# Joining the attention heads: half-tile copies on ScalarE and one GpSimd addition per pair, in place of TensorE products with a placing matrix

## The chip, the cores and the metric

One Trainium2 chip, all 8 cores. Every core runs the same program on its own share of the queries; no core waits for another. The metric is the device time of the slowest core in microseconds (us). In what follows PE is TensorE, ACT ScalarE, DVE VectorE, POOL GpSimd and SP the queue that issues the loads.

## What is computed

A decoder layer: a combined input projection, three groups of heads side by side (a gated mixer, A; stick-breaking attention, B, 8 heads of 64; a pooling mixer, C), a norm per head, an output projection, and a gated MLP. Cut to what matters here:

```
y_b = stick_breaking_attention(q, k, v)            # (S, 8 heads * 64)
y = concatenate([y_a, y_b, y_c])                   # 16 heads of 64
y = rmsnorm(y, mix_norm_g)                         # per head
x = x + y @ w_o
x = x + conv_gated_ffn(rmsnorm(x, norm2_g), ...)   # then a last rmsnorm
```

## The kernel before, in words

Each core owns two blocks of 128 queries with 2 halo tokens each, 260 columns in all (`TOK`). The tensors of a stage lie with features on the 128 partitions and tokens along the free axis. Products are made in split precision: every operand is a high part and a low part (`_hi`, `_lo`), and three products stand for one (`split_products`, lines 219 to 221); the high parts are made by ACT, the low parts by DVE or POOL.

Attention goes over 8 tiles of 256 keys, from the last to the first. A main loop of 60 steps (`for n in range(NU + AV_LAG)`, written once for each engine) takes one unit per step: in the last key tile, one unit of halo queries and then one head per unit. `last_step(n)` counts the steps of that last tile, from 0 to 12. In step s the engines work on different units: PE makes the scores of unit s, turns the weights of unit s-2, and multiplies those of unit s-4 with the values (`multiply_v`, line 1924, result in bank `y_acc`). Head h (0 to 7) is unit 1+h, so its last product falls in step 5+h, and DVE then adds it into `y_sb[:, h]` (`add_y`, line 1468, semaphore `y_added`).

The value operand holds the high and the low part of a head's 64 columns next to each other, so that `y_sb[:, h]` has the product with the high part on partitions 0 to 63 and that with the low part on 64 to 127. The two must be added, and the heads of a pair (2j, 2j+1) must come to lie on the lower and upper half of one tile `y_t[:, 2+j]`. This is the join. The kernel before does it on PE: `join_heads(j)` multiplies `y_sb` of both heads with `comb` (line 2034), a matrix of ones and zeros in plain 32-bit floats that is built at the start by a POOL memset (line 796) and 4 DVE copies (line 1553), and ACT copies the bank to `y_t` (`copy_b`, line 1172). Joins 0 and 1 stand in steps 8 and 9, joins 2 and 3 behind the loop, after `turn_heads(0)`.

What follows on the joined heads, in pairs of tiles called groups (`ORDER`: C first, then A, then B):

- ACT squares a group (`square_y(q)`, lines 1186 and 1187; q = 2 needs joins 0 and 1, q = 3 joins 2 and 3);
- PE sums the squares per head (`sum_heads(q)`, line 2047);
- DVE takes the mean (`head_means`, lines 1583 and 1584) and POOL the power -1/2 (`inverse_heads`, line 912);
- DVE spreads the factors (`spread_heads`, lines 1591 and 1592) and PE transposes them (`turn_heads(g)`, line 2069);
- DVE applies them (`norm_y`, line 1597), ACT makes the high part (`high_y`, line 1201) and DVE the low part (`low_y`, line 1602);
- PE multiplies with the output weights (`output`, lines 219 to 221), whose parts come from a load by SP (line 750), ACT (`high_o`, line 1196) and DVE or POOL (`low_o`, lines 1617 and 967).

The order on every engine is the order of the program text. In the last steps this is, for ACT: gates of the unit, `high_att`, then what is written under its step (`scale_c` in 5, `square_y(0)` and `high_o(0)` in 6, `square_y(1)` and `high_o(1)` in 7, `square_y(2)` in 10, `high_o(2)` and `high_o(3)` in 11 and 12). For PE: scores, first product with the values, turn, then `sum_heads(0)` and `(1)` in steps 7 and 8, joins 0 and 1 in 8 and 9, `sum_heads(2)` in 11; behind the loop `turn_heads(0)`, joins 2 and 3, `turn_heads(1)`, `output(0)` for the first two tiles, `sum_heads(3)`, and the rest of the output products.

Of the kernel before, what the change touches and what calls it, by code (L numbers as in the profile page):

```python
# [17 lines left out]
F32 = mybir.dt.float32  # L18
# [214 lines left out]
def words(shape, dt=F32):  # L233
    n = 1
    for s in shape[1:]:
        n *= s
    return (n * (2 if dt == BF16 else 4) + 31) // 32 * 32


def lay(nc, start, items):  # L240

    out = {}
    for name, shape, dt in items:
        out[name] = place(nc, name, start, shape, dt)
        start += words(shape, dt)
    return out, start
# [11 lines left out]
def memory(nc):  # L258
    persist = [
        ("ident", [P, P], F32), ("key_index", [P, TW], BF16), ("here", [P, TW], BF16), ("halo_here", [HALO_ROWS, TW], BF16),  # L260
        ("ones", [P, 2], F32), ("head_sel", [P, 2], F32), ("comb", [P, 2, P], F32), ("query_at", [P, 2, NT], F32),
        ("u", [P, 2, TOK], F32), ("v", [P, 4, 256], F32), ("p_t", [P, 2, FIRSTW], F32),
# [95 lines left out]
    assert last <= starts(b0, up)[1]  # L358

    t, _ = lay(nc, gate0 - words([P, (NBLK + 1) * 4 * HD]), [("head_spread", [P, NBLK + 1, 4, HD], F32)])  # L360
    m.update(t)
# [20 lines left out]
def build(nc, io):  # L382
    m = memory(nc)
    with ExitStack() as ctx:
        def sem(name):
            return ctx.enter_context(nc.semaphore(name))
# [4 lines left out]
        def bank(name):  # L391
# [10 lines left out]

        table_ready, const_zero, const_ready, comb_ready, carry_ready, index_ready = (
            sem(n) for n in ("table_ready", "const_zero", "const_ready", "comb_ready", "carry_ready", "index_ready"))
        stat_ready = sem("stat_ready")
# [25 lines left out]
        sguw_ready, window_step, window_mean, pooled_done = sem("sguw_ready"), sem("window_step"), sem("window_mean"), sem("pooled_done")  # L431
        sgu_done, sb_done, ya_done, pool_done, yc_done, yb_done, yb_copied = (
            sem(n) for n in ("sgu_done", "sb_done", "ya_done", "pool_done", "yc_done", "yb_done", "yb_copied"))

# [356 lines left out]
        def _(pool):  # L791
# [3 lines left out]
            pool.memset(m["head_sel"][:], 0.0).then_inc(const_zero, 1)  # L795
            pool.memset(m["comb"][:], 0.0).then_inc(const_zero, 1)
            pool.wait_ge(const_zero, 3)
            pool.affine_select(out=ident[:], in_=ident[:], compare_op=ALU.not_equal, fill=1.0, base=0,
# [103 lines left out]
            def clear_pads():  # L902

                pool.wait_ge(job_done, 4 * (NT - 1))
                pool.memset(m["v_pad"][:], 0.0).then_inc(pads_zero, 1)

            def inverse_heads(g):
                cols, w = group_cols(g), 2 * len(GROUPS[g])
                pool.wait_ge(head_mean, 2 * g + 2)
                if g == 0:  # L910
                    pool.wait_ge(stat_ready, 1)
                pool.tensor_tensor(m["y_stat"][:, 1, :, cols], m["y_stat"][:, 0, :, cols], m["minus_half"][:, 0:3 * w].rearrange("p (b c) -> p b c", b=NBLK + 1), ALU.pow).then_inc(head_pow, 1)
# [27 lines left out]
            for n in range(NU + AV_LAG):  # L940
                J = job_before(n)
                if J is not None and k_job(J):
                    low_k(J)
                if n < NU:
                    weigh(n)
                if n + 2 < NU:
                    bring_carry(n + 2)
                X, s = x_step(n)
                for Y, q in x_quarters(n):
                    low_x(Y, q)  # L950
                if X is not None and s == mean_step(X):
                    inverse_rms(X)
                if n == 2:
                    subtract_token()
                if n == 5:
                    pool.wait_ge(v_mean, 1)
                    pool.tensor_tensor(m["v_stat"][:, 2], m["v_stat"][:, 1], m["minus_half"][:, 0:16], ALU.pow).then_inc(v_pow, 1)
                if n == FIRST[1] + 3:
                    clear_pads()
                if n == FIRST[1] + 2:  # L960

                    pool.wait_ge(mix_loaded, 32)
                    pool.affine_select(out=m["sgu_w"][:], in_=m["sgu_w"][:], compare_op=ALU.is_ge, fill=0.0, base=0,
                                       pattern=[[0, 4], [1, P]], channel_multiplier=-1).then_inc(sguw_ready, 1)
# [4 lines left out]

            for g in range(len(GROUPS)):  # L970
                inverse_heads(g)
            for dc in POOL_WO:
# [34 lines left out]
        def _(act):  # L1007
# [161 lines left out]

            def copy_b(j):  # L1170
                act.wait_ge(yb_done, j + 1)
                act.activation(m["y_t"][:, 2 + j], proj[j % 2][:, 0:TOK], ACT.Copy).then_inc(yb_copied, 1)

# [29 lines left out]
            for n in range(NU + AV_LAG):  # L1203
# [10 lines left out]
                step = last_step(n)  # L1214
                if step in (9, 10):
                    copy_b(step - 9)
                if TURN_LAG <= n < NU + TURN_LAG:
# [17 lines left out]
                if step in (6, 7):  # L1235
                    high_o(step - 6)
                if step == 10:
                    act.wait_ge(yb_copied, 2)
                    square_y(2)
                if step in (11, 12):  # L1240
                    high_o(step - 9)
            copy_b(2)
            high_y(0)
            high_y(1)
            copy_b(3)
            act.wait_ge(yb_copied, 4)
            square_y(3)
# [86 lines left out]
        def _(dve):  # L1334
# [211 lines left out]
            mean_rms(X_PREV)  # L1546
            dve.wait_ge(const_ready, 5)
            dve.wait_ge(const_zero, 3)
            for half in range(2):
                rs = slice(half * HD, (half + 1) * HD)  # L1550
                for e in range(2):

                    dve.tensor_copy(m["comb"][rs, e, e * HD:(e + 1) * HD], ident[rs, rs]).then_inc(comb_ready, 1)
            take("v", 1)
# [244 lines left out]
        def _(pe):  # L1799
# [223 lines left out]

            def join_heads(j):

                pe.wait_ge(y_added, sum_index(0, 2 * j + 1) + 1)
                if j < 2:
                    pe.wait_ge(ya_done, j + 1)
                else:
                    pe.wait_ge(yb_copied, j - 1)  # L2030
                if j == 0:
                    pe.wait_ge(comb_ready, 4)
                for e in range(2):
                    mm = pe.matmul(proj[j % 2][:, 0:TOK], m["comb"][:, e], m["y_sb"][:, 2 * j + e], start=e == 0, stop=e == 1)
                mm.then_inc(yb_done, 1)

            def sum_heads(q):
# [12 lines left out]
            def turn_heads(g):  # L2050
# [7 lines left out]
                for at in GROUPS[g]:  # L2058
                    bank, i = factor_bank(at), at - GROUPS[g].start
                    cs = slice(2 * i, 2 * i + 2)  # L2060
                    if at == 4:
                        pe.wait_ge(yb_copied, 4)
                        pe.wait_ge(y_added, len(SUMS))
# [26 lines left out]
            for n in range(NU + AV_LAG):  # L2090
# [229 lines left out]
```

## Time and profile before

| | us |
|---|---|
| median of 2 runs | 567.68 (567.5 to 567.86) |
| the profiled execution | 569.99 |
| its slowest core, from first to last instruction (core 0) | 568.3 |
| its fastest core (core 2) | 561.3 |
| busy in core 0: PE, DVE, ACT, POOL | 548.6, 390.9, 314.7, 285.2 |
| mean granted clock of PE: core 0, core 2 | 0.986, 0.999 |

The profiled execution took 1.7 us more than its slowest core's span. A granted clock of 1 is 2.4 GHz, of 0.5 is 1.2 GHz. Times inside a core are counted from that core's first instruction.

### The profile page before, as it was taken

To read this page: it belongs to the slowest core of one execution; us is meant where nothing else is said; L and a number is where in the kernel's file an instruction comes from. 1 tells how busy PE (TensorE), PEld (TensorE's weight loads), DVE (VectorE), ACT (ScalarE), POOL (GpSimd) and SP (SyncE) were. 2 spreads that over 40 slices of the span, in tenths; PEclk is the share of its full clock that TensorE was granted. 3 is DMA by queue.
4 is the path that set the end of the run, shared out by engine and by line. 5 is a ranking of instruction groups with operands and counts; after the bars stand their busy time and mean duration, and the time that the engine had idled before them with its cause. 6 is when DMAs were issued, how large, how long until landed. Compare 5 with 4: busy or idle time off the path is not lost.

```text
span 568.3 us, 10579 instructions; the slowest of 8 cores (561.3 to 568.3 us)
## 1 busy us (share of the span) xinstructions
PE 548.6 (97%) x3858; PEld 510.0 (90%) x3858; DVE 390.9 (69%) x669; ACT 314.7 (55%) x596; POOL 285.2 (50%) x305
## 2 busy tenths in 40 slices
PE   7999999999999999999999999998999999999995
PEld 7898899999999899998998979997999999988884
DVE  2979968695766798667678965756767777765512
ACT  5776575354544565554455753546766677544401
POOL 5633578351414366483544443754988988700000
PEclk9999999999999999999999968999999999999999
DMA  8986835253443516123034131952766656127601
GB/s 230 334 272 168 226 131 132 92 112 107 98 126 75 148 45 144 53 68 104 22 91 143 45 110 55 312 172 100 241 218 204 219 187 200 63 110 225 219 3 74
DMA packets 35459, 80.68 MB, mean 142 GB/s; under 512 B 6480, under 2 KB 15056, under 8 KB 35280
## 3 DMA queue, kind: packets, MB, share of 16 engines
q1 hardware_dynamic: 35408, 80.01, 46.9%
q8 instruction: 31, 0.51, 0.4%
q14 instruction: 20, 0.16, 0.1%
HBM read 68.97 MB, written 1.05 MB: 123 GB/s over the span
## 4 chain that ended last, share of the span: by engine, by line
PE 73%; DVE 11%; issue 5%; ACT 4%; DMA 3%; POOL 2%; SPq 1%; DVEq 0%; POOLq 0%; ACTq 0%
PE proj L219 11%; PE proj L221 11%; PE proj L220 11%; PE turned L219 4%; PE turned L220 4%; PE turned L221 4%; PE z L219 3%; PE z L221 3%; PE z L220 3%; PE z L1884 3%; PE turned L1905 3%; PE y_acc L1924 2%; DMA w_raw<-in_w_first 2%; PE y_acc L1921 1%; DVE x_lo L1709 1%
## 5 line engine op out<-in xcount | busy, mean ns | idle before, releaser
L987 POOL TENSOR_TENSOR up_lo<-up_raw,up_hi 128x1024 fp32r<-128x1024 f32 x28 | 67.2, 2411 | 21.7 <-ACT up_hi L1260 21.2
L219 PE MATMUL proj<-x_hi,wk_hi 128*128 128x256 f32 x256 | 74.4, 291 | 0.9 <-DVE wk_lo L1346 0.8
L220 PE MATMUL proj<-x_lo,wk_hi 128*128 128x256 f32 x256 | 72.4, 283 | 0.0
L221 PE MATMUL proj<-x_hi,wk_lo 128*128 128x256 f32 x256 | 72.4, 283 | 0.0
L857 POOL COPY carry<-keep 128x2 f32<-128x2 f32 (+1 forms) x56 | 10.8, 192 | 94.4 <-DVE keep L1422 52.5
L219 PE MATMUL proj<-wv_hi,x_hi 128*128 128x512 f32 x128 | 52.3, 408 | 0.0
L219 PEld LDWEIGHTS proj<-x_hi,wk_hi 128*128 128x128 f32 x256 | 48.8, 191 | 1.4 <-DVE wk_lo L1346 1.1
L221 PE MATMUL proj<-wv_hi,x_lo 128*128 128x512 f32 x128 | 50.1, 391 | 0.0
L220 PE MATMUL proj<-wv_lo,x_hi 128*128 128x512 f32 x128 | 50.0, 391 | 0.0
L220 PEld LDWEIGHTS proj<-x_lo,wk_hi 128*128 128x128 f32 x256 | 48.9, 191 | 0.0
L221 PEld LDWEIGHTS proj<-x_hi,wk_lo 128*128 128x128 f32 x256 | 48.8, 191 | 0.0
L813 POOL TENSOR_TENSOR x_lo<-x_raw,x_hi 128x512 fp32r<-128x512 f32 x30 | 39.2, 1312 | 17.5 <-ACT x_hi L1038 17.5
L1441 DVE TENSOR_TENSOR att<-turned,att 128x512 fp32r<-128x512 f32 x48 | 32.3, 674 | 14.4 <-ACT att L1110 14.4
L863 POOL TENSOR_TENSOR gate<-keep,gate 128x512 f32<-128x512 f32 (+1 forms) x36 | 41.1, 1142 | 0.0
L1099 ACT ACTIVATE gate<-z 128x512 f32<-128x512 f32 (+1 forms) x36 | 20.6, 571 | 36.1 <-PE z L1884 33.8
L219 PE MATMUL z<-x_hi,up_hi 128*128 128x260 f32 x128 | 36.6, 286 | 3.5 <-POOL up_lo L987 1.4
L220 PE MATMUL z<-x_lo,up_hi 128*128 128x260 f32 x128 | 36.1, 282 | 0.0
L221 PE MATMUL z<-x_hi,up_lo 128*128 128x260 f32 x128 | 36.1, 282 | 0.0
L1004 POOL TENSOR_TENSOR x_stat<-x_stat,minus_half 128x1 f32<-128x1 f32 x2 | 1.1, 560 | 68.0 <-DVE x_stat L1766 68.0
L839 POOL TENSOR_TENSOR k_lo<-k_raw,k_hi 128x512 fp32r<-128x512 f32 x16 | 22.4, 1400 | 24.0 <-ACT k_hi L1066 24.0
L1468 DVE TENSOR_TENSOR y_sb<-y_sb,y_acc 128x260 f32<-128x260 f32 x56 | 23.3, 416 | 15.8 <-PE y_acc L1924 13.1
L987 POOL TENSOR_TENSOR up_lo<-up_raw_more,up_hi 128x1024 fp32r<-128x1024 f32 x12 | 31.0, 2590 | 4.6 <-ACT up_hi L1260 4.6
(375 smaller groups left out, 1901.7 us busy)
## 6 DMA issues: line engine op xcount, KB each, us to landing
up_raw<-in_w_up SPq DMA_DIRECT2D x30, 512.0 KB, 4.5
wd_raw<-in_w_down SPq DMA_DIRECT2D x22, 512.0 KB, 4.6
x_raw<-in_x_tiles SPq DMA_DIRECT2D x28, 256.0 KB, 3.8
x_tok<-in_x_tokens SPq DMA_DIRECT2D x14, 512.0 KB, 3.7
up_raw_more<-in_w_up SPq DMA_DIRECT2D x14, 512.0 KB, 4.7
w_raw<-in_w_first SPq DMA_DIRECT2D x11, 512.0 KB, 9.0
k_t<-k_hi SPq DMA_DIRECT2D x32, 128.0 KB, 2.4
k_t<-k_lo SPq DMA_DIRECT2D x32, 128.0 KB, 2.4
```

The costliest lines, as they stand in the source:

```text
L219: pe.matmul(out, sh, mh, start=first and i == 0, stop=False)
L220: pe.matmul(out, sh, ml, start=False, stop=False)
L221: mm = pe.matmul(out, sl, mh, start=False, stop=last and i == n - 1)
L813: pool.tensor_tensor(x_low(X)[:, ks, 0:w], x_raw(X, q), x_high(X)[:, ks, 0:w].bitcast(F32), ALU.subtract).then_inc(xlo_done, 1)
L839: pool.tensor_tensor(low[:], k_raw(e)[:], high[:].bitcast(F32), ALU.subtract).then_inc(k_split, 1)
L863: pool.tensor_tensor(g, m["keep"][0:r, n % RING, 0:w, 1:TW + 1], g, ALU.mult).then_inc(weighted, 1)
L987: pool.tensor_tensor(m["up_lo"][:, i % 4], up_raw(i).rearrange("p (k f) -> p k f", k=KD), m["up_hi"][:, i % 4].bitcast(F32), ALU.subtract) ...
L1099: act.activation(m["gate"][0:r, n % RING, 0:w], zz, ACT.Sigmoid).then_inc(gate_done, 1)
L1441: dve.tensor_tensor(att_columns(r, 1, own), turned[r % 2][:].rearrange("p (c t) -> p c t", t=P), att_columns(r, 0, own).bitcast(F32), ALU. ...
L1468: dve.tensor_tensor(y_h, y_h, y_acc[:, 0:TOK], ALU.add).then_inc(y_added, 1)
L1884: mm = pe.matmul(out, m["q_t"][:, h, a, own], k_t[T % 2][:, h], start=a == 0, stop=a == 1)
L1905: mm = pe.transpose(bank[:, (2 * c + x) * P:(2 * c + x + 1) * P], gate[:, x, keys], ident[:])
```

## The change

The join leaves PE. `comb`, its making, the semaphore `comb_ready`, `join_heads` and `copy_b` go. ACT instead moves half tiles of 64 partitions by 260 columns from one partition half to the other (`shift_y(h)`, one copy for an even head, two for an odd one), and POOL adds two tiles of 128x260 once per pair (`join_y(j)`). `shift_y(h)` stands in step 5+h on ACT, joins 0, 1 and 2 in steps 7, 9 and 11 on POOL, join 3 behind the loop; `inverse_heads(0)` and `(1)` move on POOL from behind the loop into steps 9 and 10. `y_shift` lies over a tile of the first stages that is no longer used.

```diff
-            pool.memset(m["comb"][:], 0.0).then_inc(const_zero, 1)
...
+            def join_y(j):
+
+                if j == 0:
+                    pool.wait_ge(job_done, NJOBS)
+                pool.wait_ge(y_shifted, 3 * j + 3)
+                pool.tensor_tensor(m["y_t"][:, 2 + j], m["y_sb"][:, 2 * j], m["y_shift"][:, j], ALU.add).then_inc(yb_done, 1)
...
+                step = last_step(n)
+                if step in (7, 9, 11):
+                    join_y((step - 7) // 2)
+                if step in (9, 10):
+                    inverse_heads(step - 9)
...
-            for g in range(len(GROUPS)):
-                inverse_heads(g)
+            join_y(3)
+            inverse_heads(2)
+            inverse_heads(3)
...
-            def copy_b(j):
-                act.wait_ge(yb_done, j + 1)
-                act.activation(m["y_t"][:, 2 + j], proj[j % 2][:, 0:TOK], ACT.Copy).then_inc(yb_copied, 1)
+            def shift_y(h):
+
+                act.wait_ge(y_added, sum_index(0, h) + 1)
+                here, there = slice(h % 2 * HD, h % 2 * HD + HD), slice((1 - h % 2) * HD, (2 - h % 2) * HD)
+                act.activation(m["y_shift"][here, h // 2], m["y_sb"][there, h], ACT.Copy).then_inc(y_shifted, 1)
+                if h % 2:
+                    act.wait_ge(y_shifted, 3 * (h // 2) + 1)
+                    act.activation(m["y_sb"][here, h - 1], m["y_sb"][here, h], ACT.Copy).then_inc(y_shifted, 1)
...
                 if step in (6, 7):
                     high_o(step - 6)
+                if step is not None and step >= 5:
+                    shift_y(step - 5)
                 if step == 10:
-                    act.wait_ge(yb_copied, 2)
+                    act.wait_ge(yb_done, 2)
                     square_y(2)
                 if step in (11, 12):
                     high_o(step - 9)
-            copy_b(2)
             high_y(0)
             high_y(1)
-            copy_b(3)
-            act.wait_ge(yb_copied, 4)
+            act.wait_ge(yb_done, 4)
             square_y(3)
...
-                    dve.tensor_copy(m["comb"][rs, e, e * HD:(e + 1) * HD], ident[rs, rs]).then_inc(comb_ready, 1)
...
-            def join_heads(j):
...
                     if at == 4:
-                        pe.wait_ge(yb_copied, 4)
+                        pe.wait_ge(sb_done, 2)
...
-                if step in (8, 9):
-                    join_heads(step - 8)
...
             turn_heads(0)
-            join_heads(2)
-            join_heads(3)
             turn_heads(1)
```

## Rows read from the trace of the kernel before

**Rows 1.** View of cores: span, mean granted PE clock
```profile
core 0: 568.3 us, clock 0.986
...
core 2: 561.3 us, clock 0.999
...
core 4: 566.7 us, clock 0.988
```

**Rows 2.** Tile `y_acc` on cores 0, 2, 4: count, ns min/median/max, first to last start
```profile
L2069 PE MATMUL y_acc<-ident,head_spread x6: 220/270/328, 345.7 to 350.5; 128*128 128x128 f32 x4, 4*128 4x4 f32 x2
...
L2069 PE MATMUL y_acc<-ident,head_spread x6: 220/272/328, 339.7 to 344.5; 128*128 128x128 f32 x4, 4*128 4x4 f32 x2
...
L2069 PE MATMUL y_acc<-ident,head_spread x6: 220/270/328, 344.2 to 349.0; 128*128 128x128 f32 x4, 4*128 4x4 f32 x2
```

**Rows 3.** Windows: length, busy PE PEld DVE ACT POOL, clock, DMA; last row core 2
```profile
326.00:328.00 2.00, 1.10 (x9) 0.89 (x9) 1.98 (x4) 1.00 (x5) 2.00 (x2) 1.00 0.00 0
...
330.00:332.00 2.00, 2.00 (x11) 1.45 (x11) 1.19 (x5) 0.93 (x1) 1.36 (x2) 0.63 0.03 12
332.00:334.00 2.00, 2.00 (x6) 1.52 (x6) 1.83 (x4) 0.35 (x2) 1.41 (x1) 0.50 0.00 0
...
342.00:344.00 2.00, 2.00 (x11) 2.00 (x11) 0.28 (x2) 0.00 (x0) 2.00 (x1) 0.50 0.36 98
...
326.00:328.00 2.00, 1.09 (x10) 0.89 (x9) 1.99 (x4) 1.11 (x4) 2.00 (x1) 1.00 0.00 0
```

**Rows 4.** Timeline of PE, core 2: start, length, line, tiles, idle before and releaser
```profile
327.76 0.71 PE L1924 MATMUL y_acc<-att,v_t 128*128 128x260 f32 x4 [0.91 <-DVE y_sb L1468]
328.31 1.34 PE L2047 MATMUL misc<-head_sel,y_sq 128*128 128x2 f32 x12
...
331.15 2.02 PE L2034 MATMUL proj<-y_sb,comb 128*128 128x260 f32 x8
...
333.99 0.39 PE L219 MATMUL z<-y_hi,wo_hi 128*128 128x260 f32 x1
```

**Rows 5.** Timeline of ACT, core 2, and line 1269 grouped
```profile
314.04 0.63 ACT L1100 ACTIVATE z<-z 128x512 f32<-128x512 f32 x1
...
327.59 0.62 ACT L1187 ACTIVATE y_sq<-y_t 128x512 f32<-128x512 f32 x1
...
L1269 ACT ACTIVATE x_sq<-x x8: 403/404/407, 354.5 to 369.5; 128x260 f32<-128x260 f32 x8
```

**Rows 6.** Timeline of DVE, core 2
```profile
314.70 0.75 DVE L1424 TENSOR_TENSOR_SCAN keep<-z,keep,here 128x256 f32<-128x256 f32 x1
...
327.21 0.41 DVE L1468 TENSOR_TENSOR y_sb<-y_sb,y_acc 128x260 f32<-128x260 f32 x1
...
330.37 0.42 DVE L1468 TENSOR_TENSOR y_sb<-y_sb,y_acc 128x260 f32<-128x260 f32 x1 [0.91 <-PE y_acc L1924]
...
331.93 0.27 DVE L1592 COPY head_spread<-y_stat 4x256 f32<-4x256 f32 x1
...
333.27 0.87 DVE L1602 SCALAR_TENSOR_TENSOR y_lo<-y_t,g_mix,y_hi 128x260 fp32r<-128x260 f32 x2
```

**Rows 7.** POOL timeline, core 2; lines 983 (POOL) and 1617 (DVE) grouped, core 0
```profile
324.70 1.19 POOL L863 TENSOR_TENSOR gate<-keep,gate 128x512 f32<-128x512 f32 x1
...
L983 POOL TENSOR_TENSOR x_sum<-x_sum,x_sq x6: 742/750/1547, 360.8 to 368.6; 128x260 f32<-128x260 f32 x6
...
L1617 DVE TENSOR_TENSOR wo_lo<-wo_raw,wo_hi x6: 1202/1212/1833, 321.2 to 354.3; 128x1024 fp32r<-128x1024 f32 x6
```

**Rows 8.** Tile `comb`, core 0; line 2034 on core 4; PE timeline, core 0
```profile
L2034 PE MATMUL proj<-y_sb,comb x16: 382/564/802, 322.7 to 334.8; 128*128 128x260 f32 x16
L1553 DVE COPY comb<-ident x4: 180/188/193, 70.1 to 70.5; 64x64 f32<-64x64 f32 x4
...
L2034 PE MATMUL proj<-y_sb,comb x16: 382/564/802, 324.0 to 336.9; 128*128 128x260 f32 x16
...
336.84 0.59 PE L219 MATMUL z<-y_hi,wo_hi 128*128 128x260 f32 x1
```

More of the change, by code:

```diff
@@ L260, in memory @@
         ("ident", [P, P], F32), ("key_index", [P, TW], BF16), ("here", [P, TW], BF16), ("halo_here", [HALO_ROWS, TW], BF16),
-        ("ones", [P, 2], F32), ("head_sel", [P, 2], F32), ("comb", [P, 2, P], F32), ("query_at", [P, 2, NT], F32),
+        ("ones", [P, 2], F32), ("head_sel", [P, 2], F32), ("query_at", [P, 2, NT], F32),
         ("u", [P, 2, TOK], F32), ("v", [P, 4, 256], F32), ("p_t", [P, 2, FIRSTW], F32),
@@ L358, in memory @@
     assert last <= starts(b0, up)[1]
+    t, _ = lay(nc, pre["x_tok"], [("y_shift", [P, NHB // 2, TOK], F32)])
+    m.update(t)
     t, _ = lay(nc, gate0 - words([P, (NBLK + 1) * 4 * HD]), [("head_spread", [P, NBLK + 1, 4, HD], F32)])
@@ L401, in build @@
         xr_loaded, w0_loaded = sems("xr_loaded", XQ), sem("w0_loaded")
-        table_ready, const_zero, const_ready, comb_ready, carry_ready, index_ready = (
-            sem(n) for n in ("table_ready", "const_zero", "const_ready", "comb_ready", "carry_ready", "index_ready"))
+        table_ready, const_zero, const_ready, carry_ready, index_ready = (
+            sem(n) for n in ("table_ready", "const_zero", "const_ready", "carry_ready", "index_ready"))
         stat_ready = sem("stat_ready")
@@ L431, in build @@
         sguw_ready, window_step, window_mean, pooled_done = sem("sguw_ready"), sem("window_step"), sem("window_mean"), sem("pooled_done")
-        sgu_done, sb_done, ya_done, pool_done, yc_done, yb_done, yb_copied = (
-            sem(n) for n in ("sgu_done", "sb_done", "ya_done", "pool_done", "yc_done", "yb_done", "yb_copied"))
+        sgu_done, sb_done, ya_done, pool_done, yc_done, y_shifted, yb_done = (
+            sem(n) for n in ("sgu_done", "sb_done", "ya_done", "pool_done", "yc_done", "y_shifted", "yb_done"))
         ysq_done, head_sums, head_mean, head_pow, head_spread_done, head_bc, y_normed, y_high, y_split = (
@@ L795, in _ @@
             pool.memset(m["head_sel"][:], 0.0).then_inc(const_zero, 1)
-            pool.memset(m["comb"][:], 0.0).then_inc(const_zero, 1)
-            pool.wait_ge(const_zero, 3)
+            pool.wait_ge(const_zero, 2)
             pool.affine_select(out=ident[:], in_=ident[:], compare_op=ALU.not_equal, fill=1.0, base=0,
@@ L1214, in _ @@
                 step = last_step(n)
-                if step in (9, 10):
-                    copy_b(step - 9)
                 if TURN_LAG <= n < NU + TURN_LAG:
@@ L1546, in _ @@
             mean_rms(X_PREV)
[L1547 to L1551, printed above, removed]
-                    dve.tensor_copy(m["comb"][rs, e, e * HD:(e + 1) * HD], ident[rs, rs]).then_inc(comb_ready, 1)
             take("v", 1)
@@ L2022, in gate_products @@
                     mm.then_inc(sgu_done, 1)
-            def join_heads(j):
[L2026 to L2035, printed above, removed]
             def sum_heads(q):
```

## The prediction, made before the change was run

> **What bounds the kernel now.** I read the view of cores first, because the metric is the slowest core. The spans differ by 7 us although all cores run the same program, and the longer ones have the lower mean clock [rows 1]. Then I looked for the place of that difference. The transposes of the third group of factors (`turn_heads(2)`) start at 345.7 us on core 0, at 339.7 on core 2 and at 344.2 on core 4 [rows 2]. Span minus that start is 222.6, 221.6 and 222.5 us [rows 1, 2]: behind this point all cores need the same to 1 us, so nearly the whole spread is made just where the joins stand. What decides the metric is therefore when the slowest core reaches `turn_heads(2)`; about 222 us of PE-bound work follow, which the change does not touch.
>
> The windows say why core 0 comes 6 us later than core 2. In 326 to 328 us PE is busy 1.10 of 2 us on core 0 and 1.09 on core 2. On core 0 the granted clock then falls to 0.63 in 330 to 332 and stands at 0.50 (1.2 GHz) through 342 to 344; core 2 has a mean of 0.999 over its span [rows 1, 3]. With like work in front, one core falls and the other does not. On core 0 at half clock PE still works all the time, so there the loss is products at double length.
>
> At full clock (core 2) the last steps are a chain over all engines. PE waits 0.91 us for the addition of head 5 on DVE before the product of head 6 [rows 4]; DVE waits 0.91 us for the product of head 7 [rows 6]. Joins 2 and 3 take 331.15 to 333.17, and the first output product starts at 333.99 [rows 4], just as DVE delivers the low part of `y_t` from 333.27 on [rows 6]. So the joins there lie beside a DVE chain that ends at nearly the same time.
>
> **The change, part by part.**
>
> *The making of `comb`.* Four DVE copies of 0.19 us and a memset, near 70 us and at the start [rows 8]. PE is not released by them in that stretch; I cost them at nothing. If they were on the path, 0.8 us would be the most.
>
> *PE's joins.* 16 records leave PE, 8 in front of the loop's end and 8 behind it. The last 8 are 2.02 us at full clock [rows 4]; at half clock their records reach 0.802 instead of 0.382 us [rows 8], so about 4 us. Joins 0 and 1 lie in front of PE's wait of 0.91 us, which only grows: nothing gained. Joins 2 and 3 could give 0 to 2.0 us at full clock, and up to 4 at half clock, if whatever comes next were ready.
>
> *`shift_y(0)` in step 5.* One more ACT instruction ahead of the gates of the next unit. The nearest row is an SBUF to SBUF activation of 128x260, 0.40 us [rows 5]; a copy on 64 partitions streams the same 260 columns, so I take 0.35 to 0.40. It lies on the path: ACT's gate ends at 314.67 and DVE's scan starts at 314.70 [rows 5, 6], and DVE then works without a gap into step 10. +0.35 us (bounds 0 and 0.40).
>
> *`join_y(1)` on POOL.* The nearest row for one addition is 0.75 us (1.55 at most) [rows 7]. POOL comes free at 325.89 [rows 7], 326.24 after the delay above, just as DVE starts `low_o(1)`, which reads two SBUF tiles. Such an operation takes 1.20 us, but 1.83 us where POOL's gate product ran beside it [rows 7]. So the addition can hold DVE for up to 0.63 us; I take 0.5, as its end lies 0.56 us behind DVE's start. DVE's addition of head 5, queued behind it, comes that much later. Bounds 0 and 0.63.
>
> On this point the Trainium skill, "SBUF — State Buffer", section "SBUF: two separate sides", says that VectorE with two SBUF inputs and GpSimd take one port pair as "an exclusive lock, not a bandwidth split". By that rule DVE waits for all that is left of the addition, by a sharing rule it would only slow down in part; the 1.83 us row is on the side of the lock, and it speaks against moving work to POOL at this place.
>
> *`shift_y(5)` ahead of `square_y(2)`.* This is the largest term. The squares of group 2 ended at 328.21 [rows 5], and PE took `sum_heads(2)` at 328.31 with no wait [rows 4]. Now ACT first waits for the addition of head 5, done at 327.62 [rows 6] plus 0.35 plus 0.5 = 328.5, then makes two copies (0.7 us) and the squares (0.7 us): 329.95. So `sum_heads(2)` starts at 330.0, 1.65 us later. Behind it in PE's queue stands the product of head 7, and for that wait the addition, `head_means(2)`, `norm_y(0)` and `spread_heads(1)` on DVE, then PE's `turn_heads(1)`, and on ACT `shift_y(7)`, `high_o(3)` and `high_y(0)`. Everything from 330.37 [rows 6] moves by 1.65.
>
> *What the gone joins give back.* `spread_heads(1)`, which ended at 332.20 [rows 6], ends at 333.85. PE's `turn_heads(1)` stood behind the joins until 333.17 and could start there; now it waits for the spread until 333.9, so of the 2.0 us nothing is left. The low part that frees the output products comes 1.65 us later than 333.27 [rows 6], and the first of these starts near 335.5 instead of 333.99. At full clock the sum is 0.35 + 0.5 + 0.8 = +1.65, less 0.15 for PE's small slack: +1.5 us (bounds +0.4 and +2.0). The SP queue waits for joins only before its fifth load of `w_up`, long past; its loads of `w_o` move with DVE's low parts.
>
> *The same at half clock (core 0).* Here the joins cost about 4 us on PE's own path, and the first output product stood at 336.84 [rows 8]. New: `sum_heads(2)` at 328.3 + 1.65 = 330.0, by core 2's time for it [rows 4]; it and head 7's product take 2.06 us at full clock (328.31 to 330.37) [rows 4, 6], estimated 3.3 at half; from the addition of head 7 to the first output product core 2 needs 3.62 us (330.37 to 333.99) [rows 4, 6], mostly DVE and ACT, 4.1 with a slower PE. That is 337.4, and I take +0.7 us (bounds 0 and +1.3). So even there the 4 us are eaten by the later chain.
>
> *The clock.* PE loses 16 of its fullest records between 322.7 and 334.8 us [rows 8], in the stretch where it was already busy only 1.10 of 2 us [rows 3], and it gets new waits: behind head 3, behind head 4, 0.7 us more ahead of `sum_heads(2)`, and ahead of `turn_heads(1)` and the output. On core 0 the clock fell after such a half-empty stretch and came back only after the output products had run without a break [rows 3, 8]. I therefore expect all cores to go to 1.2 GHz there, at least as early as core 0, and none to recover during joins that no longer exist. The Trainium skill, "TensorE: Matmul & The Clock Gate", section "What's actually happening", puts it so: "the default state is throttled, and activity releases the throttle". By that sentence taking dense products out costs clock.
>
> **The sum.** On the profile's own time: core 0 keeps its half-clock stretch and gets +0.7. But core 4 comes to the joins 1.3 us later than core 0 (324.0 against 322.7) [rows 8]; with the same stretch it is the slowest: 568.3 + 0.7 + 1.3 = 570.3 us of span, and with the 1.7 us around the span 572.0. The profiled execution, 569.99, lies 2.3 us above the median of the runs, 567.68, so in these the slowest core had less of the slow clock. From the median the sum is 567.7 + 1.5 = 569.2 with no more slow clock than before. Between the two I take 570.8.
>
> **The rivals.**
>
> 1. *Clock as before, only the longer chain.* For it: in four windows core 2 kept the full clock after 1.09 of 2 us busy [rows 3]. Against it: PE gets emptier still. Time: 569.2 us (568.2 to 569.7).
> 2. *Faster: PE is the path.* ACT's copies hide in waits and the squares of group 2 are not late. Then joins 2 and 3 come off: 567.7 - 1.9 = 565.8 us, and 564 if on a slow-clock core all 4 us count. For it: on core 0 PE has no gap from 328 on [rows 3]. Against it: `shift_y(5)` stands in program order ahead of `square_y(2)` and needs head 5. It decides if `sum_heads(2)` starts less than 0.5 us later than now.
> 3. *No change,* the chain's delay and PE's gain cancel: 567.7 us.
>
> **How the numbers follow.** Forecast (slow clock on all cores and the longer chain, 569.6 to 572.8): 0.58. Rival 1: 0.20. Rival 2: 0.14. Rival 3: 0.08. The time is that of the forecast, 570.8. The range 567.4 to 572.8 takes in the first, second and fourth case and leaves out rival 2 and a tail, under 0.2. Faster or slower by over 2% (11 us, about what a measurement of this kernel can tell from no change) is beyond every case: 0.01 each, within 2% 0.98.
>
> **What would show it.** The windows of all cores from 322 to 346: clock 0.50 on all of them. On ACT, `square_y(2)` directly behind two copies of line `shift_y`, ending near 330 instead of 328.2. `low_o(1)` on DVE near 1.7 us. PE idle ahead of `sum_heads(2)` and ahead of `turn_heads(1)`. `turn_heads(2)` of the slowest core past 347. I am wrong if `sum_heads(2)` is not late, if cores keep 2.4 GHz through 326 to 340, or if the ACT copies take far from 0.4 us.

## The result, and the profile after

The changed kernel is slower: time after over time before is 1.008, with a 95% interval from 1.0058 to 1.0102, so about 4.5 us of 568. The medians in the table hold some executions in which half the chip was slowed for a long stretch whatever the kernel; the ratio leaves these out, and the medians of the others are 568.3 before and 572.7 after (573.0 without one execution that isn't among the 13), a rise of 4.4 to 4.7 us.

| | before | after |
|---|---|---|
| median of all runs, us | 568.49 of 10 | 574.02 of 13 |
| profiled execution, us | 569.99 | 571.86 |
| span of the slowest core, us | 568.3 | 570.1 |
| mean span of the eight cores, us | 564.0 | 569.4 |
| PE busy on the slowest core, us | 548.6 | 547.1 |
| mean granted clock, lowest and highest core | 0.986, 0.999 | 0.975, 0.981 |

The view of cores of the kernel after answers to [rows 1]:

```profile
core 0: 569.3 us, clock 0.979
core 1: 570.1 us, clock 0.975
...
core 6: 568.8 us, clock 0.981
```

Before, the spans lay 7 us apart and core 2 kept its clock. Now they lie within 1.3 us, and all eight have a lower clock than the worst core's before (0.986). The slowest core lost only 1.8 us, but the mean core 5.4. The two profiled executions stand only 1.9 us apart because the one of before is 1.7 us above that median of 568.3, and the one of after, the fastest of its kernel, about 1 us below its own. The other executions show the same shift of the clock: in 63 executions of the kernel before that the ratios below rest on, 82% of the cores had a mean clock of 0.99 or more; in ten of the kernel after, no core had (0.973 to 0.984).

The transposes of the third group (`turn_heads(2)`) answer to [rows 2]; their lines on core 0 and on core 1 after:

```profile
L2066 PE MATMUL y_acc<-ident,head_spread x6: 220/272/328, 347.6 to 352.4; 128*128 128x128 f32 x4, 4*128 4x4 f32 x2
...
L2066 PE MATMUL y_acc<-ident,head_spread x6: 220/270/328, 348.4 to 353.2; 128*128 128x128 f32 x4, 4*128 4x4 f32 x2
```

From there to the end core 1 needs 570.1 - 348.4 = 221.7 us, no more than the 221.6 to 222.6 of [rows 1, 2]. So the whole loss is made ahead of this point. To compare cores I need a start as well, because they come to the last unit at slightly different times. I take the first of the gate products; here core 2 of before, and core 1 of after:

```profile
L2021 PE MATMUL proj<-sgu_w,v_pad x32: 170/263/356, 313.5 to 317.0; 128*128 128x2 f32 x16, 128*128 128x128 f32 x16
```

```profile
L2031 PE MATMUL proj<-sgu_w,v_pad x32: 170/263/356, 314.9 to 318.5; 128*128 128x2 f32 x16, 128*128 128x128 f32 x16
```

Below, **D** is the start of `turn_heads(2)` minus this start, so it is the length of the stretch in which the joins stand. Before, D was 26.2 to 26.6 us on the four cores at full clock (339.7 - 313.5 = 26.2 on core 2), 27.8 on one whose clock was low for about 3 us, 29.3 on two with about 7 us, and 32.1 on core 0 with about 14. After, it is 33.3 to 34.2 on all eight (348.4 - 314.9 = 33.5 on core 1); the mean of the cores went from 28.0 to 33.7.

Windows, columns as in [rows 3]; first one of core 0 before, then those of core 1 after:

```profile
324.00:326.00 2.00, 1.78 (x12) 1.34 (x11) 2.00 (x6) 1.29 (x4) 1.30 (x3) 1.00 0.75 256
```

```profile
324.00:326.00 2.00, 1.27 (x13) 1.18 (x13) 2.00 (x4) 1.93 (x6) 1.34 (x1) 1.00 0.14 29
326.00:328.00 2.00, 1.04 (x6) 0.67 (x5) 2.00 (x7) 1.27 (x4) 1.55 (x3) 0.50 0.60 234
...
330.00:332.00 2.00, 1.20 (x4) 0.93 (x4) 1.39 (x3) 1.93 (x5) 2.00 (x2) 0.50 0.72 213
...
336.00:338.00 2.00, 0.87 (x4) 0.45 (x3) 1.55 (x5) 1.95 (x4) 1.13 (x2) 0.50 0.00 0
...
344.00:346.00 2.00, 2.00 (x12) 2.00 (x11) 1.52 (x3) 0.00 (x0) 1.89 (x1) 0.50 0.25 102
346.00:348.00 2.00, 2.00 (x16) 2.00 (x16) 0.00 (x0) 0.00 (x0) 0.00 (x0) 0.88 0.74 262
```

The granted clock is 0.50 (1.2 GHz) from 326 to 346, about 20 us, where core 0 before had it low from 330.5 to 344.2 [rows 3]. It fell 4.5 us sooner, after a stretch in which PE was busy 1.27 of 2 us instead of 1.78, and PE has holes while it is low: 1.20 and 0.87 of 2 us busy at half speed. The other seven cores fell between 324.9 and 326.8 and rose between 345.4 and 347.3.

PE's timeline on core 1 after, to be held against [rows 4] (core 1 runs 1.4 us behind core 2 of before at the gate products):

```profile
328.58 1.05 PE L1915 MATMUL turned<-ident,gate 128*128 128x128 f32 x4
330.03 1.20 PE L1934 MATMUL y_acc<-att,v_t 128*128 128x260 f32 x4 [0.40 <-DVE y_sb L1485]
332.07 2.20 PE L2044 MATMUL misc<-head_sel,y_sq 128*128 128x2 f32 x12 [0.83 <-ACT y_sq L1206]
...
338.16 1.70 PE L2066 MATMUL turned<-ident,head_spread 128*128 128x128 f32 x6 [1.28 <-DVE head_spread L1602]
339.78 0.59 PE L219 MATMUL z<-y_hi,wo_hi 128*128 128x260 f32 x1
```

PE now idles 0.83 us ahead of `sum_heads(2)`, where it had no wait, and 1.28 us ahead of `turn_heads(1)`, where the joins stood. Why the squares are late stands in ACT's timeline of the same core, which answers to [rows 5]:

```profile
329.67 0.22 ACT L1123 ACTIVATE att<-att_halo 128x16 fp32r<-128x16 f32 x1 [1.79 <-PE turned L1915]
...
330.40 0.42 ACT L1188 ACTIVATE y_shift<-y_sb 64x260 f32<-64x260 f32 x1
330.84 0.42 ACT L1191 ACTIVATE y_sb<-y_sb 64x260 f32<-64x260 f32 x1
...
331.40 0.62 ACT L1206 ACTIVATE y_sq<-y_t 128x512 f32<-128x512 f32 x1
```

The squares stand directly behind the two copies of `shift_y(5)`, and the copies behind the attention copies, which waited 1.79 us for PE's transposes at half clock (the line of 328.58). DVE on the same core, to [rows 6, 7]:

```profile
316.58 0.75 DVE L1441 TENSOR_TENSOR_SCAN keep<-z,keep,here 128x256 f32<-128x256 f32 x1 [0.45 <-ACT z L1114]
...
327.99 1.56 DVE L1627 TENSOR_TENSOR wo_lo<-wo_raw,wo_hi 128x1024 fp32r<-128x1024 f32 x1
329.48 0.41 DVE L1485 TENSOR_TENSOR y_sb<-y_sb,y_acc 128x260 f32<-128x260 f32 x1
...
335.47 0.43 DVE L1485 TENSOR_TENSOR y_sb<-y_sb,y_acc 128x260 f32<-128x260 f32 x1 [3.12 <-PE y_acc L1934]
```

Here `low_o(1)` takes 1.56 us instead of 1.20, and DVE then stands 3.12 us for PE's product of head 7. Last, POOL's additions of the first two pairs on the same core:

```profile
323.62 1.72 POOL L913 TENSOR_TENSOR y_t<-y_sb,y_shift 128x260 f32<-128x260 f32 x1
...
327.73 0.74 POOL L913 TENSOR_TENSOR y_t<-y_sb,y_shift 128x260 f32<-128x260 f32 x1
```

### The profile page after: what moved, and what is told of

The parts are those of the page before. It is cut to its first block, busy times and chain, and to the rows that moved or that the text cites. A ratio compares the mean times of both kernels' runs of the same rounds, so it can differ in the third digit from the quotient of the medians.

```text
span 570.1 us, 10550 instructions; the slowest of 8 cores (568.8 to 570.1 us)
## 1 busy us (share of the span) xinstructions
PE 547.1 (96%) x3842; PEld 509.5 (89%) x3842; DVE 390.0 (68%) x665; ACT 318.2 (56%) x604; POOL 287.8 (50%) x308
## 4 chain that ended last, share of the span: by engine, by line
PE 77%; DVE 7%; issue 5%; ACT 4%; POOL 3%; DMA 2%; SPq 1%; DVEq 0%; POOLq 0%; ACTq 0%
PE proj L219 11%; PE proj L221 11%; PE proj L220 11%; PE turned L219 5%; PE turned L220 5%; PE turned L221 5%; PE z L219 4%; PE z L221 4%; PE z L220 4%; PE z L1894 3%; PE turned L1915 3%; PE y_acc L1934 2%; DMA w_raw<-in_w_first 2%; PE y_acc L1931 1%; DVE wv_lo L1363 1%
## 5 line engine op out<-in xcount | busy, mean ns | idle before, releaser
L1277 ACT ACTIVATE up_hi<-up_raw 128x1024 fp32r<-128x1024 f32 x30 | 31.5, 1053 | 4.4 <-PE turned L221 3.2
```

What stands on the lines that cost most here:

```text
L1277: act.activation(m["up_hi"][:, i % 4], up_raw(i).rearrange("p (k f) -> p k f", k=KD), ACT.Copy).then_inc(wu_high, 1)
```

## The experiments

Two causes lie on top of each other: a longer chain over ACT, DVE and PE, and more time at half clock. The theory is the forecast's, both. Its rivals are that the chain alone does it, or the clock alone. "Fell" counts the cores whose clock went to 0.50 in this stretch, early ahead of 328 us, late behind 330.5; the column and D are read from one profiled execution of each kernel, the ratio from several, and it is to the kernel before.

| kernel | ratio [95%] | fell | D, us |
|---|---|---|---|
| before | 1 | 4 of 8 | 26.2 to 32.1 |
| after | 1.008 [1.0058, 1.0102] | 8, early | 33.3 to 34.2 |
| e1_after_fill | 1.0061 [1.0028, 1.0094] | 8, late | 29.6 to 31.2 |
| e2_after_order | 1.0055 [1.003, 1.0079] | 8, early | 32.1 to 33.8 |
| e3_before_fill | 0.9946 [0.9913, 0.9978] | 1 | 26.2 to 28.1 |
| e4_before_copies | 1.0059 [1.0028, 1.0089] | 8 | 29.4 to 34.9 |
| e5_thin_joins | 1.0062 [1.0035, 1.0088] | 8, 7 early | 30.6 to 33.2 |
| e6_after_fill_waits | 1.0085 [1.0055, 1.0115] | 6, late | 28.5 to 33.0 |
| e7_order_fill_waits | 1.0042 [1.0002, 1.0083] | 8, late | 29.6 to 31.5 |
| e8_before_fill3 | 0.9965 [0.9947, 0.9982] | 0 | 26.7 to 26.9 |
| e9_thin_01 | 1.0035 [1.0006, 1.0063] | 8, mostly early | 28.8 to 31.4 |
| e10_thin_23 | 1.0029 [1.0003, 1.0056] | 8, middle | 29.7 to 31.2 |
| e11_before_fill_again | 0.9951 [0.9927, 0.9975] | 0 | 26.2 to 27.0 |
| e12_fill_pool_part | 0.9991 [0.9962, 1.0019] | 4 | 27.7 to 30.7 |

**e1_after_fill.** The changed kernel with products of the joins' kind given back to PE; they go to a PSUM bank that nobody reads.

```diff
+            def fill(count):
+
+                pe.wait_ge(u_gelu, 1)
+                pe.wait_ge(sb_done, 2)
+                for _ in range(count):
+                    pe.matmul(proj[0][:, 0:TOK], ident[:], m["u"][:, 0], start=True, stop=True)
...
+                if step in (8, 9):
+                    fill(2)
                 if step == 11:
                     sum_heads(2)
             turn_heads(0)
+            fill(4)
             turn_heads(1)
```

> The changed kernel, with plain 32-bit products of 128x260 put back on PE at the places of the four joins (2 each behind the sums of steps 8 and 9, 4 behind turn_heads(0)), writing to a bank that nobody reads; the output is unchanged. Theory 1 (the loss is mostly the clock: without these products all cores fall to 1.2 GHz from about 326 us and stay there for 20 us): the half-clock stretch is absent on some cores and shorter on the others, PE has more work, and yet the kernel is faster than the changed one: 568.5 to 570.5 us, ratio to before 1.000 to 1.004. Theory 2 (the loss is the longer chain over ACT, DVE and POOL): the products are added work, the kernel stays at 572 to 575 us, ratio 1.007 to 1.012.

Measured: 1.0061, between the ranges of the two theories, so the ratio decides nothing. The trace does: all cores still fell, but only at 331 to 335, and for 3 to 7 us instead of 20, and the mean D dropped from 33.7 to 30.9 although PE had more work. So work on PE does move the clock, but this filler costs too. PE on core 2:

```profile
336.88 3.83 PE L2039 MATMUL proj<-u,ident 128*128 128x260 f32 x8
```

At half clock the last four products take 3.83 us right in the chain, as the old joins did.

**e2_after_order.** The changed kernel with the squares ahead of the copies on ACT.

```diff
-                if step is not None and step >= 5:
-                    shift_y(step - 5)
                 if step == 10:
                     act.wait_ge(yb_done, 2)
                     square_y(2)
+                if step is not None and 5 <= step < 12:
+                    shift_y(step - 5)
```

> The changed kernel with three ACT items reordered: square_y(2) ahead of shift_y(5) in step 10, and high_o(3) ahead of shift_y(7); nothing else. Theory 1 (clock): the sums of group 2 start about 1 us earlier, but the half-clock stretch of about 20 us stays on all cores and its end depends on the output products: 570.5 to 572.5 us, ratio 1.004 to 1.008, under half of the loss back. Theory 2 (chain): 568.5 to 570 us, ratio 1.000 to 1.003, nearly all of the loss back, with the same slow stretch.

Measured: 1.0055, D 33.0 on the mean of the cores against 33.7 after. The order that I took for the largest term is worth 0.7 us, and seven of eight cores keep their slow stretch of about 20 us (core 6 has 17). The ratio's interval overlaps that of the change. PE on core 1:

```profile
330.55 2.04 PE L2045 MATMUL misc<-head_sel,y_sq 128*128 128x2 f32 x12
...
336.78 1.70 PE L2067 MATMUL turned<-ident,head_spread 128*128 128x128 f32 x6 [1.59 <-DVE head_spread L1603]
```

The sums of group 2 now start without a wait, and PE waits 1.59 us instead of 1.28 for the spread behind them.

**e3_before_fill.** The kernel before with two unused products (`fill` as above) in PE's wait of step 10.

```diff
+                if step == 10:
+                    pe.wait_ge(yb_copied, 1)
+                    fill(2)
```

> The kernel before with two extra plain 32-bit products of 128x260 (1.04 us at full clock) behind the turn of step 10, in the 0.91 us in which PE waits for head 5; they write to a bank that nobody reads. Theory 1 (clock): the wait is filled, fewer cores fall to 1.2 GHz and for a shorter time, and more work makes the kernel faster: 565 to 567.5 us, ratio 0.993 to 0.999; span of a core that stays at 2.4 GHz 561.5 to 563. Theory 2 (chain): 0 to 0.5 us slower, 568.5 to 569 us.

Measured: 0.9946, faster than the kernel before. Cores, and PE on core 1:

```profile
core 1: 561.8 us, clock 0.999
...
core 3: 565.3 us, clock 0.991
...
core 7: 563.2 us, clock 0.996
```

```profile
327.01 1.04 PE L2042 MATMUL proj<-u,ident 128*128 128x260 f32 x4
328.08 0.71 PE L1924 MATMUL y_acc<-att,v_t 128*128 128x260 f32 x4
```

The filler lies where PE waited 0.91 us for the addition of head 5 [rows 4], and the product of head 6 now follows without a wait. Seven of eight cores keep 2.4 GHz in this stretch; core 3 alone falls, for about 3 us, and is the slowest. More work on PE made the kernel faster, which no chain of waits can explain.

**e4_before_copies.** The kernel before with ACT's twelve copies added, the joins still on PE. For an odd head the second copy goes to `y_shift` too, so that nothing reads what they write.

```diff
+                act.wait_ge(y_added, sum_index(0, h) + 1)
+                here, there = slice(h % 2 * HD, h % 2 * HD + HD), slice((1 - h % 2) * HD, (2 - h % 2) * HD)
+                act.activation(m["y_shift"][here, h // 2], m["y_sb"][there, h], ACT.Copy).then_inc(y_shifted, 1)
...
+                if step is not None and step >= 5:
+                    shift_y(step - 5)
```

> The kernel before, joins still on PE, with the 12 half-tile copies of the change added on ACT at their places, to a tile that nobody reads. This is the ACT part of the change alone; POOL and PE do what they did. Theory 1: the squares of group 2 are about 1.2 us late (head 5 first), PE's clock is somewhat worse than before because of that wait but the joins' products are there: 569.5 to 571 us, ratio 1.002 to 1.005. Theory 2 (chain only, the copies carry the whole loss): 572 to 574 us, ratio 1.007 or more.

Measured: 1.0059, between the two ranges expected, and all eight cores fell. Compared at the same length of slow stretch, D rose by 1.5 us: 29.3 to 30.8 at about 7 us, 27.8 to 29.4 at about 3, 32.1 to 33.6 at about 14. So the copies on ACT alone lengthen the chain, and they also cost clock on the four cores that had kept it; that this comes through the new holes on PE is likely, but no run here separates it.

**e5_thin_joins.** The kernel before with the joins' products cut from 260 to 2 columns; every instruction, wait and copy stays. The kernel leaves out the join of the other 258 columns, so what follows works on old values.

```diff
-                    mm = pe.matmul(proj[j % 2][:, 0:TOK], m["comb"][:, e], m["y_sb"][:, 2 * j + e], start=e == 0, stop=e == 1)
+                    mm = pe.matmul(proj[j % 2][:, 0:2], m["comb"][:, e], m["y_sb"][:, 2 * j + e, 0:2], start=e == 0, stop=e == 1)
```

> The kernel before with the joins' products cut from 260 columns to 2; every instruction, wait and copy stays at its place. So the join is left out but for 2 columns (the rest of y_t holds old values of the bank); nothing else changes. Theory 1 (clock): PE has up to 4 us less to do and no chain is longer, and still the half-clock stretch starts earlier, near 326 us, on all cores and lasts longer: 569 to 571.5 us, ratio 1.002 to 1.006. Theory 2 (PE's joins are on the path, the clock follows other things): 2 us or more faster, 566 us, ratio 0.996 or less.

Measured: 1.0062, slower, though all that was done is to take work away. Cores 2 and 7, and windows of core 7:

```profile
core 2: 571.5 us, clock 0.974
...
core 7: 567.5 us, clock 0.981
```

```profile
322.00:324.00 2.00, 1.80 (x17) 1.71 (x16) 2.00 (x5) 0.60 (x2) 0.00 (x0) 1.00 0.28 84
324.00:326.00 2.00, 1.14 (x8) 1.08 (x7) 2.00 (x7) 0.98 (x3) 1.86 (x3) 0.63 0.45 178
326.00:328.00 2.00, 1.99 (x10) 1.62 (x9) 1.19 (x2) 0.63 (x3) 2.00 (x2) 0.50 0.13 23
...
342.00:344.00 2.00, 2.00 (x11) 2.00 (x11) 0.25 (x2) 0.00 (x0) 2.00 (x1) 0.50 0.63 193
```

The clock falls between 324 and 326, as after the change, and stays low. On core 3 it fell at 324.4:

```profile
323.98 0.86 PE L1924 MATMUL y_acc<-att,v_t 128*128 128x260 f32 x4 [0.20 <-DVE y_sb L1468]
```

```profile
324.00:326.00 2.00, 2.00 (x12) 2.00 (x12) 2.00 (x6) 0.47 (x3) 0.80 (x2) 0.60 0.69 246
```

The 0.20 us are PE's only wait in the 12 us ahead of the fall, while core 2 of the kernel before kept its clock through one of 0.91 us [rows 4]. The old values reach PE only with the sums of group 2, later than the fall. So neither waits nor these values can be the cause here; the thinner products are. The clock can thus lose 0.62% by itself, net of what PE is spared. That isn't the clock's share in the change's 0.80%: the intervals are as wide as the difference, and the parts need not add up. That the chain alone does it is refuted.

**e6_after_fill_waits.** As e1, but with the filler spread over the waits:

```diff
+                if step in (8, 9, 10):
+                    fill(2)
                 if step == 11:
+                    fill(1)
                     sum_heads(2)
             turn_heads(0)
+            fill(2)
             turn_heads(1)
```

> The changed kernel in its own order, with plain 32-bit products of 128x260 in PE's waits: 2 in each of steps 8, 9 and 10, 1 ahead of the sums of step 11, 2 between turn_heads(0) and turn_heads(1); they write to a bank that nobody reads. Theory 1 and 2 together (clock and chain both cost): full clock on most cores, and the price of the chain alone stays, start of turn_heads(2) 1.5 to 2.5 us later than on a core of the kernel before at full clock: 567 to 569 us, ratio 0.997 to 1.002. Clock alone: ratio 0.993 to 0.996, as the kernel before with its wait filled. Chain alone: 1.008 or more.

Measured: 1.0085, no gain as a whole; this is the range that I had given to the chain alone. But the filler didn't do what it was for: six cores still fell, so the ratio can't tell the theories apart. Cores 2 and 7 kept the clock, and these show the chain alone. Core 7:

```profile
core 7: 563.5 us, clock 0.998
```

```profile
L2031 PE MATMUL proj<-sgu_w,v_pad x32: 170/263/356, 313.3 to 316.8; 128*128 128x2 f32 x16, 128*128 128x128 f32 x16
...
L2073 PE MATMUL y_acc<-ident,head_spread x6: 220/270/328, 341.8 to 346.6; 128*128 128x128 f32 x4, 4*128 4x4 f32 x2
```

```profile
329.95 1.39 PE L2051 MATMUL misc<-head_sel,y_sq 128*128 128x2 f32 x12 [0.40 <-ACT y_sq L1206]
```

D is 341.8 - 313.3 = 28.5 against 26.2 before, and 29.2 on core 2: the chain costs 2.3 to 3.0 us at full clock. Little of it can be the filler's: from step 9 on, PE still waits for another engine behind each group of filler. That the clock alone does it is refuted as well. What is left to the clock after the change is about 33.7 - 28.5 or 33.7 - 29.2, some 4.5 to 5 us.

**e7_order_fill_waits.** The edits of e6 and e2 together.

> The last kernel with the ACT order of e2 (square_y(2) ahead of shift_y(5), high_o(3) ahead of shift_y(7)). If both causes add up, the chain's price falls by about 1 us and the clock is held: 565 to 567 us, ratio 0.993 to 0.998, which is equal to or better than the kernel before with its wait filled (0.9946). If the order does not matter once the clock is held, it equals the last one.

Measured: 1.0042, far from the 0.993 to 0.998 expected if both causes were removed, since all cores fell; its interval overlaps that of e6 and rests on two executions. At like slow stretches D is 30.1 against 30.1 in e6 and 31.3 against 31.5, so the order gives at most 0.2 us here; the difference between the two ratios remains unsettled.

**e8_before_fill3.** As e3, with one more unused product behind `sum_heads(2)`.

```diff
                 if step == 11:
                     sum_heads(2)
+                    fill(1)
```

> The kernel before with 2 extra products behind the turn of step 10 (as e3) and 1 more behind the sums of step 11, where PE has no wait. If the cores that still fell in e3 now stay at 2.4 GHz, the slowest core gains up to 3 us for a price of 0.4 us: ratio 0.990 to 0.995. If not, it is 0.4 us slower than e3: 0.995 to 0.997.

Measured: 0.9965. No core fell and D is 26.7 to 26.9 everywhere, yet the hoped for 0.990 to 0.995 did not come: the product lies in the chain and costs most cores about 0.4 us. Two are enough.

**e9_thin_01, e10_thin_23.** As e5, with only joins 0 and 1, or only 2 and 3, cut to two columns.

```diff
+                cols = slice(0, 2 if j < 2 else TOK)
...
+                    mm = pe.matmul(proj[j % 2][:, cols], m["comb"][:, e], m["y_sb"][:, 2 * j + e, cols], start=e == 0, stop=e == 1)
```

> As e5, but only joins 0 and 1 (steps 8 and 9) are cut from 260 columns to 2; joins 2 and 3 keep theirs. Left out: the join of heads 0 to 3 but for 2 columns. If the emptied steps 8 to 10 let the clock fall, the half-clock stretch begins at 324 to 327 us as in e5, and joins 2 and 3 at half clock may end it earlier: turn_heads(2) 29 to 33 us behind the gate products (26.2 at full clock, about 33 in e5), ratio 1.003 to 1.007. If joins 2 and 3 matter more, the clock falls no earlier than in the kernel before (330 us), ratio 0.999 to 1.002.

> As e5, but only joins 2 and 3 (behind the loop) are cut to 2 columns; joins 0 and 1 keep theirs. Left out: the join of heads 4 to 7 but for 2 columns. If these products were what ended the slow stretch, it begins near 330 us as before, on more than 4 of 8 cores, and lasts 10 us or more on each: turn_heads(2) 30 to 32 us behind the gate products, ratio 1.001 to 1.005. If they only cost time, the kernel is 1 to 2 us faster: ratio 0.996 to 0.998.

Measured: 1.0035 and 1.0029. Without joins 0 and 1 most cores fell at 324 to 327 and came back at 336 to 340; without joins 2 and 3 they fell at 329.5 to 334 and came back at 342 to 345. Each pair keeps the clock up in its own place, and joins 2 and 3, once the clock has fallen, also bring it back sooner. The two add up to 0.64%, near e5's 0.62%, though each has an interval of 0.3% to either side. These kernels leave out the joins of heads 0 to 3 and of heads 4 to 7, but for 2 columns.

**e11_before_fill_again.** The kernel of e3 once more, with more rounds.

> The kernel of e3 once more, for its interval (0.9946, 0.9913 to 0.9978): clock 0.995 or more on all cores but one or two, ratio 0.993 to 0.997. If e3 was a lucky draw of the clock, the ratio comes out within 0.2% of 1.

Measured: 0.9951, interval 0.9927 to 0.9975; no core fell in this stretch. Two of its cores:

```profile
core 0: 561.3 us, clock 0.995
...
core 4: 561.1 us, clock 0.999
```

**e12_fill_pool_part.** The kernel of e3 with POOL's part of the change alone: four additions at the change's places, into a tile that nobody reads, and the two moved powers.

```diff
+                pool.tensor_tensor(m["y_shift"][:, j], m["y_sb"][:, 2 * j], m["y_sb"][:, 2 * j + 1], ALU.add).then_inc(y_shifted, 1)
...
+                step = last_step(n)
+                if step in (7, 9, 11):
+                    join_y((step - 7) // 2)
+                if step in (9, 10):
+                    inverse_heads(step - 9)
...
+            join_y(3)
+            inverse_heads(2)
+            inverse_heads(3)
```

> The kernel of e3 (the one before with PE's wait in step 10 filled, which holds the clock) plus the POOL part of the change alone: four additions of 128x260 at their places, into a tile that nobody reads, and inverse_heads(0) and (1) behind them in steps 9 and 10. ACT and PE do what they did. If the shared-port wait of DVE costs what the prediction took, low_o(1) on DVE takes 1.5 to 1.8 us instead of 1.2 and turn_heads(2) comes 0.4 to 0.8 us later than in e3 (26.2 us behind the gate products), 26.6 to 27.0: ratio 0.995 to 0.998. If POOL's part costs nothing, 26.2 and the ratio of e3.

Measured: 0.9991 where e3 and e11 had 0.9946 and 0.9951, and where 0.995 to 0.998 was expected. The four cores at full clock have D 27.7 to 27.8 instead of the expected 26.6 to 27.0; that is 1.3 us above the mean of such cores in e3 and e11 (26.4) and 1.5 above the lowest. The other four fell. DVE and then POOL on core 1, one of the former:

```profile
326.29 1.59 DVE L1632 TENSOR_TENSOR wo_lo<-wo_raw,wo_hi 128x1024 fp32r<-128x1024 f32 x1
...
330.06 0.43 DVE L1606 COPY head_spread<-y_stat 128x512 f32<-128x512 f32 x1 [0.52 <-POOL y_stat L921]
...
332.30 0.95 DVE L1606 COPY head_spread<-y_stat 128x512 f32<-128x512 f32 x1
333.17 0.81 DVE L1607 COPY head_spread<-y_stat 4x256 f32<-4x256 f32 x1
```

```profile
326.76 5.50 POOL L921 TENSOR_TENSOR y_stat<-y_stat,minus_half 128x12 f32<-128x12 f32 x2
332.23 1.61 POOL L914 TENSOR_TENSOR y_shift<-y_sb 128x260 f32<-128x260 f32 x2
```

DVE pays three times: 0.39 us on `low_o(1)`, 0.52 us of waiting for POOL's powers, which begin later and take longer (5.50 us for two, 4.51 before), and 0.95 and 0.81 instead of 0.43 and 0.27 us on the two copies of `spread_heads(1)` beside two additions.

## Why the prediction was right in direction and wrong in size

The forecast was 570.8 us, 3.1 above the median of before, with a range up to 572.8. Measured is a rise of 0.8%, 4.5 us, and a median of all executions of 574.0, outside the range; the median of those that the ratio rests on, 572.7 to 573.0, is at its very edge. So the range ended too low, by little. The forecast's case came true and the rivals did not: it was not the clock of before, nor faster, nor unchanged. What failed are the sizes of two terms, +1.5 at full clock and +0.7 at half clock, and the choice of a value between the two sums. Step by step:

- *Where it is decided.* Right: 221.7 us follow `turn_heads(2)` as before.
- *Making of `comb`, 0.* Its removal showed nowhere: the gate products of the eight cores start at 313.5 to 315.0 after, and at 313.5 to 315.1 before.
- *`shift_y(0)`, +0.35.* Right in kind, and a little over its bound of 0.40. The scan starts at 316.58; with the 1.4 us between the cores taken off it is 315.2 against 314.70 [rows 6], some 0.4 to 0.5. The copy takes 0.42 us on 64 partitions, hardly other than the 0.40 for 128 [rows 5].
- *`join_y(1)` on POOL, +0.5.* `low_o(1)` became 0.36 us longer, within the bounds. But the step took only this one collision. As e12 shows, POOL's part is worth 1.3 to 1.5 us by itself at full clock. Here the step failed: it did not follow the later additions and the moved powers on POOL to what DVE does beside them.
- *`shift_y(5)` ahead of `square_y(2)`, +1.65.* The place was right (0.83 us idle ahead of the sums), and at full clock the sums came at 329.95 on core 7 of e6, where 330.0 was forecast. After the change it was 332.07 on core 1, or 330.67 with the 1.4 us taken off, 2.4 us late, since the half clock also delays PE's transposes that ACT waits for. But the instruction order isn't the price: with the order turned, e2 gave back only 0.7 us, as PE then waits longer for the spread, and e7 next to nothing.
- *Nothing left of the joins' 2 to 4 us.* Right: PE waits 1.28 us for the spread where they stood.
- *Full clock, +1.5.* This term failed. Measured are 2.3 and 3.0 us on the two cores of e6 that kept it, above the bound of 2.0. ACT's part (e4) is 1.5 us, POOL's part (e12) 1.3 to 1.5; of the latter the sum had 0.5.
- *Half clock on core 0, +0.7.* This term failed. Core 0 lost 1.9 us (347.6 against 345.7 [rows 2]), above the bound of 1.3. Its PE after the change:

```profile
330.21 2.20 PE L2044 MATMUL misc<-head_sel,y_sq 128*128 128x2 f32 x12 [0.40 <-ACT y_sq L1206]
...
337.92 0.58 PE L219 MATMUL z<-y_hi,wo_hi 128*128 128x260 f32 x1
```

The sums were forecast at 330.0 and the first output product at 337.4; it came at 337.92, 1.1 us later than before (336.84 [rows 8]). There my sum ended. The way from there to `turn_heads(2)` it put at no change, and that took 9.7 us instead of 8.9, since the clock came back at 347.1 us instead of 344.2 (its mean was 0.71 in 346 to 348, and 0.95 in 344 to 346 before). I had let core 0 keep its own stretch of about 14 us, and it became about 20.
- *The late core, +1.3.* Only 0.8 on core 1 (348.4 against 347.6) and 1.0 on core 3, the latest (348.6).
- *Clock low on all cores.* Right: eight of eight, and earlier than core 0 before. "Activity releases the throttle" in the Trainium skill, "TensorE: Matmul & The Clock Gate", section "What's actually happening", agrees with e5 (clock lost by thinner products alone) and e3 (clock kept by unused ones).
- *"Between the two I take 570.8".* This step failed, and it cost the range. The sum on the profile's own time was 572.0, and the profiled execution took 571.86. That is luck: three errors nearly cancel, 1.9 for 0.7, 1.0 for 1.3, and a third behind `turn_heads(2)`, where core 0 before needed 222.6 us, with a wait of 0.8 us of PE for `x_lo`, and the slowest cores after 221.5 to 221.7 without one. I then drew the sum toward 569.2 because most executions of before had less slow clock than the profiled one. But the forecast itself said that after the change every core has the slow stretch; then the luck of before is gone, and its lower median gives no discount. In the executions of after that the ratio compares, the cores' mean clocks are 0.973 to 0.984 and the times 571.86 to 575.34.

What stays open: how much of the 0.8% each cause holds, since no run removes one of them whole and leaves the other; and whether another place on POOL or ACT would let the join leave PE without loss, which was not tried. The best version seen is neither of the two kernels but e3 and e11, about 0.5% below before.

## What to carry to other kernels

Before taking products off PE, look at the granted clock around them: where some cores already fall to 1.2 GHz, the products may be what holds 2.4 GHz on the others. Here two unused products in one wait gained 0.5%, and thinning the joins' 16 records lost 0.6%. PE's busy share alone doesn't tell: on core 3 of e5 the clock fell in a window in which PE was busy all the time. When a sum ends at one instruction, ask which clock the work behind it gets. A slow stretch that falls on some cores by luck is a hidden loss of the kernel before, and a change that gives it to every core moves the median by more than the slowest core of one profile: about 4.5 us against 1.8 here. When work goes to POOL, follow every addition and everything moved behind it, and ask at each what DVE does at that moment.

## What the runs showed of the hardware that was not expected

Taking away 258 of 260 columns of 16 matmul records, with every instruction and wait kept, made the kernel 0.62% slower (e5), and adding two products made it 0.5% faster (e3, e11).

A DVE copy with a single SBUF input, 128x512 in fp32, took 0.95 us beside POOL's additions and 0.43 without them (e12). The other side pays as well: an addition on POOL took 1.72 us instead of 0.74 in the changed kernel, in the step of `low_o(0)` on DVE. The Trainium skill, "SBUF — State Buffer", section "SBUF: two separate sides", says that the pair of ports shared by GpSimd and VectorE is taken for a whole instruction by whichever starts first. The trace is near that: the copy began 0.07 us behind an addition and grew by 0.52 us, most of what was left of that addition's 0.74, not all.
